# Recurrent stage of a two-block transformer kernel: the order of dense products, convolution taps and recurrence steps

## What was changed

A product that was done in four parts of six matmuls is now done in two parts of twelve, at eight named places of a tile; the other places hold no dense part. The taps stand at named places as well: fifteen beside the inverse and the steps behind it, and one behind each of the six states; what is left of the 31 is done, as before, at the last part of the next GLU half. The reciprocals of the two norms become list entries of their own (`kkinv`, `gninv`), later than the operation ahead of them.

```diff
 def tile_ahead(j):
-    k, r, v, g = (parts(what, 4) for what in (("rkv", j, 1), ("rkv", j, 0), ("rkv", j, 2), ("glu", j, 1)))
-    return (k + [("lw2", j)] + r[:2] + [("mix", j, 1), ("scan", j)] + r[2:] + [("la2", j)] + v[:2] + [("mix", j, 0), ("kk", j)]
-            + v[2:3] + [("lg2", j)] + v[3:] + [("kkss", j)] + g[:1] + [("mix", j, 2)] + g[1:2] + [("kkb", j)] + g[2:3] + [("bonus", j)]
-            + g[3:] + [("at", j)])
+    k, r, v, g = (parts(what, 2) for what in (("rkv", j, 1), ("rkv", j, 0), ("rkv", j, 2), ("glu", j, 1)))
+    return {("ip", 1): k[:1] + [("conv", 1)], ("iy", 1): k[1:] + [("lw2", j), ("conv", 3)],
+            ("iy", 2): r[:1] + [("mix", j, 1), ("conv", 3)], ("inv", 2): [("scan", j)],
+            ("iy", 3): r[1:] + [("la2", j), ("conv", 2)], ("inv", 3): [("mix", j, 0)],
+            ("iy", 4): v[:1] + [("kk", j)], ("inv", 4): [("lg2", j)], ("ip", 5): [("kkss", j)],
+            ("iy", 5): v[1:] + [("kkinv", j), ("conv", 2)], ("tav", 0): g[:1] + [("mix", j, 2), ("kkb", j), ("conv", 2)],
+            ("rr", 0): g[1:] + [("bonus", j), ("at", j), ("conv", 2)]}
+
+def gates_ahead():
+    dense = [f for m in range(GATES_IN) for f in parts(("gate2", m), 2)]
+    places = [("ip", 1), ("iy", 1), ("iy", 2), ("inv", 2), ("iy", 3), ("inv", 3), ("iy", 4), ("iy", 5), ("tav", 0), ("rr", 0)]
+    return {place: [f, ("conv", 2)] for place, f in zip(places, dense)}
...
-        ahead = tile_ahead(j + 1) if j + 1 < KT else [f for m in range(GATES_IN) for f in parts(("gate2", m), 4)]
+        ahead = tile_ahead(j + 1) if j + 1 < KT else gates_ahead()
...
-        def slot(taps):
-            got = [ahead.pop(0)] if ahead else []
-            while ahead and ahead[0][0] != "part":
-                got.append(ahead.pop(0))
-            return got + [("conv", j, taps)]
+        def behind(step, level=0):
+            return [(f[0], j, f[1]) if f[0] == "conv" else f for f in ahead.get((step, level), [])]
...
         out += [("akv", j, 0), ("akv", j, 1), ("inv", j, 1, 0), ("opv", j, 0), ("opv", j, 1)]
+        if j:
+            out.append(("gninv", j - 1))
         for lv in range(1, LEVELS + 1):
             out += [("ip", j, 0, lv), ("ip", j, 1, lv)]
             if lv == 1 and j:
                 out += [("gnb", j - 1), ("gnend", j - 1)]
-            out += slot(2)
-            out += [("iy", j, 0, lv), ("iy", j, 1, lv)] + slot(2)
+            out += behind("ip", lv)
+            out += [("iy", j, 0, lv), ("iy", j, 1, lv)] + behind("iy", lv)
...
             if lv < LEVELS:
-                out += [("inv", j, 0, lv), ("inv", j, 1, lv)] + slot(2)
-        out += [("tav", j, 0), ("tav", j, 1)] + slot(1) + [("rr", j, 0), ("rr", j, 1)] + slot(1)
+                out += [("inv", j, 0, lv), ("inv", j, 1, lv)] + behind("inv", lv)
+        out += [("tav", j, 0), ("tav", j, 1)] + behind("tav") + [("rr", j, 0), ("rr", j, 1)] + behind("rr")
         out += [("opa", j, 0), ("opa", j, 1)] + last[:1] + [("pt", j, 0), ("pt", j, 1)] + last[1:2] + [("qq", j, 0), ("qq", j, 1)]
-        out += ahead + ([("re", j + 1)] if j + 1 < KT else [])
+        out += [("re", j + 1)] if j + 1 < KT else []
         for c in range(1, NCK - 1):
-            out += [("st", j, c)] + last[1 + c:2 + c]
+            out += [("st", j, c), ("conv", j, 1)] + last[1 + c:2 + c]
...
                     emptied_by(dve.tensor_scalar(nrt[:, :], bank(f)[:, 0:2 * TT], KK_EPS * KK_EPS, None, ALU.max), f)
+                elif kind == "kkinv":
                     dve.wait_ge(kkroot_done, j + 1)
                     dve.reciprocal(nrt[:, :], nrt[:, :]).then_inc(nrm_ready, 1)
```

More of the change, by code:

```diff
@@ L147, in first_tile @@
             + [("xn", 0), ("scale", 1, 0), ("hidden", 0)] + last1 + [("xput", 0)] + [("lw2", 0), ("la2", 0)] + own1 + [("scan", 0), ("hidden", 1), ("kk", 0)]
-            + v + [("lg2", 0), ("kkss", 0), ("mix", 0, 2)] + g1 + [("kkb", 0)] + g0 + [("bonus", 0), ("at", 0), ("re", 0)])
+            + v + [("lg2", 0), ("kkss", 0), ("kkinv", 0), ("mix", 0, 2)] + g1 + [("kkb", 0)] + g0 + [("bonus", 0), ("at", 0), ("re", 0)])
 def rwkv_order():
@@ L181, in rwkv_order @@
             if lv < LEVELS:
-                out += [("inv", j, 0, lv), ("inv", j, 1, lv)] + slot(2)
-        out += [("tav", j, 0), ("tav", j, 1)] + slot(1) + [("rr", j, 0), ("rr", j, 1)] + slot(1)
+                out += [("inv", j, 0, lv), ("inv", j, 1, lv)] + behind("inv", lv)
+        out += [("tav", j, 0), ("tav", j, 1)] + behind("tav") + [("rr", j, 0), ("rr", j, 1)] + behind("rr")
         out += [("opa", j, 0), ("opa", j, 1)] + last[:1] + [("pt", j, 0), ("pt", j, 1)] + last[1:2] + [("qq", j, 0), ("qq", j, 1)]
-        out += ahead + ([("re", j + 1)] if j + 1 < KT else [])
+        out += [("re", j + 1)] if j + 1 < KT else []
         for c in range(1, NCK - 1):
-            out += [("st", j, c)] + last[1 + c:2 + c]
+            out += [("st", j, c), ("conv", j, 1)] + last[1 + c:2 + c]
         out.append(("ost", j))
     gates = [f for m in range(GATES_IN, 16) for f in parts(("gate2", m), 1)]
-    behind = [[("gnm", KT - 1)], [("gnv", KT - 1)], [("gnb", KT - 1), ("gnend", KT - 1)], [("aoput", KT - 1)], [("aoload", KT - 1)], []]
-    behind += [[("aosplit", k), ("aosplit", k + 1)] for k in range(0, KT, 2)]
+    then = [[("gnm", KT - 1)], [("gnv", KT - 1), ("gninv", KT - 1)], [("gnb", KT - 1), ("gnend", KT - 1)], [("aoput", KT - 1)], [("aoload", KT - 1)], []]
+    then += [[("aosplit", k), ("aosplit", k + 1)] for k in range(0, KT, 2)]
     for m, f in enumerate(gates):
-        out += [f] + (behind[m] if m < len(behind) else [])
+        out += [f] + (then[m] if m < len(then) else [])
     return out
@@ L2194, in _ @@
                     emptied_by(dve.tensor_scalar(gnt[:, :], bank(f)[:, 0:2 * TT], 1.0 / RN, GN_EPS, ALU.mult, ALU.add), f)
+                elif kind == "gninv":
                     dve.wait_ge(gnroot_done, j + 1)
```

## What the kernel has to compute

```python
proj = h @ w_in[l]                                   # r, k, v, GLU input, gates
rkv = rkv + (_token_shift(rkv) - rkv) * mu_rkv[l]
kk = _heads(k * k_k); kk = kk / jnp.maximum(jnp.linalg.norm(kk, axis=-1, keepdims=True), 1e-12)
# recurrence over tokens, per head of 64 (state S is 64 x 64)
sa = jnp.einsum('bhvk,bhk->bhv', S, -kk_t)
S = S * w_t[:, :, None, :] + sa[..., None] * (kk_t * a_t)[:, :, None, :] + v_t[..., None] * k_t[:, :, None, :]
o_t = jnp.einsum('bhvk,bhk->bhv', S, r_t)
...
u = glu_in[..., :D_CONV] * jax.nn.sigmoid(glu_in[..., D_CONV:])
u = conv(u, conv_w) + conv_b                         # depthwise, 31 taps in the past
u = silu(layernorm(u))
```

## Baseline

| | |
|---|---|
| time, median of 3 runs | 2250.59 us (2247.04 to 2252.44) |
| the profiled execution, its own time | 2251.5 us |
| its span | 2249.7 us |
| TensorE (PE) busy | 2103.1 us, 93% |
| VectorE (DVE) busy | 1188.6 us, 53% |
| ScalarE (ACT) busy | 800.9 us, 36% |
| GpSimd (POOL) busy | 736.3 us, 33% |
| mean granted TensorE clock | 0.971 of full speed |
| tap on VectorE (line 2005) | 240 in the span, mean 881 ns, 752 ns median |
| steady tile, from the same step to the next tile's | about 80.5 us |

### One profiled run, no edit

How to read it: one execution, slowest core, us unless ns; L and a number is a source line. 1 busy time by engine, 2 the same in 40 slices (tenths; PEclk the granted TensorE clock), 3 DMA queues, 4 the chain that set the end, 5 groups by cost and what they waited for, 6 DMA issues and landing times. The chain is left out here.

```text
span 2249.7 us, 34219 instructions
## 1 busy us (share of the span) xinstructions
PE 2103.1 (93%) x13936; PEld 1650.2 (73%) x13936; DVE 1188.6 (53%) x1963; ACT 800.9 (36%) x1292; POOL 736.3 (33%) x347
## 2 busy tenths in 40 slices
PE   6898989999999999988999999999999998999997
PEld 5775567887788888766777776676777787888885
DVE  6427775333652342738778668777813456523322
ACT  2336655223332232443333333333333434322321
POOL 0221021444344444542232133223223443444442
PEclk9989999999899999999999999999999999999998
DMA  7531011533232333231101111101122322233331
GB/s 263 187 128 38 30 47 66 175 116 95 70 98 94 94 96 97 82 106 41 34 32 46 34 34 45 43 29 44 44 85 98 122 94 76 93 94 98 99 95 57
DMA packets 51450, 186.51 MB, mean 83 GB/s; under 512 B 5728, under 2 KB 6880, under 8 KB 50784
## 3 DMA queue, kind: packets, MB, share of 16 engines
q1 hardware_dynamic: 47520, 174.49, 23.8%
q10 hardware_dynamic: 3776, 9.83, 1.2%
HBM read 178.01 MB, written 6.29 MB: 82 GB/s over the span
## 5 line engine op out<-in xcount | busy, mean ns | idle before, releaser
L680 POOL TENSOR_TENSOR wlo<-raw,whi 128x1024 fp32r<-128x1024 f32 x266 | 644.5, 2424 | 1337.8 <-ACT whi L1295 1337.7
L765 PE MATMUL psum<-ah,whi 128*128 128x512 f32 x1288 | 538.2, 418 | 26.5 <-POOL wlo L680 16.0
L766 PE MATMUL psum<-ah,whi 128*128 128x512 f32 x1288 | 512.0, 398 | 0.0
L767 PE MATMUL psum<-ah,wlo 128*128 128x512 f32 x1288 | 511.6, 397 | 0.0
L1295 ACT ACTIVATE whi<-raw 128x1024 fp32r<-128x1024 f32 x266 | 280.2, 1054 | 367.2 <-PE psum L767 304.0
L765 PEld LDWEIGHTS psum<-ah,whi 128*128 128x128 f32 x1288 | 247.5, 192 | 98.2 <-POOL wlo L680 26.1
L767 PEld LDWEIGHTS psum<-ah,wlo 128*128 128x128 f32 x1288 | 247.2, 192 | 54.3
L766 PEld LDWEIGHTS psum<-ah,whi 128*128 128x128 f32 x1288 | 248.3, 193 | 43.5 <-issue 0.2
L2005 DVE SCALAR_TENSOR_TENSOR x<-upad,vec,x 128x512 f32<-128x512 f32 x240 | 211.5, 881 | 5.2
L765 PE MATMUL psum<-hidden,whi 128*128 128x512 f32 x536 | 213.0, 397 | 0.0
L766 PE MATMUL psum<-hidden,whi 128*128 128x512 f32 x536 | 212.7, 397 | 0.0
(11 more groups left out here) (340 smaller groups left out, 2916.8 us busy)
## 6 DMA issues: line engine op xcount, KB each, us to landing
raw<-in_w SPq DMA_DIRECT2D x322, 512.0 KB, 3.5
x<-in_x SPq DMA_DIRECT2D x1, 2048.0 KB, 7.9
x_kept<-x ACTq DMA_DIRECT2D x1, 2048.0 KB, 9.7
ao_kept<-ao ACTq DMA_DIRECT2D x8, 256.0 KB, 2.0
aof<-ao_kept ACTq DMA_DIRECT2D x1, 2048.0 KB, 10.8
x<-x_kept ACTq DMA_DIRECT2D x1, 2048.0 KB, 8.4
out<-x SPq DMA_DIRECT2D x1, 2048.0 KB, 6.3
lwt<-in_lw ACTq DMA_DIRECT2D x8, 128.0 KB, 2.0
```

The lines of the kernel that those rows point to most:

```text
L680: pool.tensor_tensor(wlo[:, s % NHL, :], raw_of(SPLITS[s]), whi[:, s % NHL, :].bitcast(F32), ALU.subtract).then_inc(lo_done, 1)
L765: pe.matmul(dst, wh, h_, start=first, stop=False)
L766: pe.matmul(dst, wh, l_, start=False, stop=False)
L767: return pe.matmul(dst, wl, h_, start=False, stop=last)
```

## Expected

The prediction took TensorE to set the pace in the recurrent stage, idling some 5 of about 80.5 us a tile. With 3 us saved and 6 lost in seven tiles, less 3 in the last, it forecast 18 us slower: 2268 us, range 2245 to 2285.

## On the chip

The edit cost 2.5% of the run time.

| | before | after |
|---|---|---|
| time, median of 4 runs | 2248.82 us (2246.37 to 2252.44) | 2305.01 us (2304.0 to 2306.4) |
| ratio of the times, 95% interval | | 1.0249 (1.0231 to 1.0267) |
| span of the profiled execution | 2249.7 us | 2303.5 us |
| TensorE busy | 2103.1 us | 2122.3 us |
| VectorE busy | 1188.6 us | 1188.5 us |

The change made the kernel 2.5% slower. VectorE does the same work, and TensorE has the same 13936 matmuls, but is busy 19 us longer, at a lower mean clock.

A forecast was written before the change was run, and what follows sets the result against it.

The forecast's parts named there:

- VectorE starts 5.5 to 7 us late, TensorE loses some 6 us a tile, chain of states included: At a tile's end, eleven taps (8.3 us) and the gate product (0.7 us) delay emptying the next tile's first products.
- The chain of states: Six steps with a 0.75 us tap each, where VectorE idles 0.61 us: 0.15 to 0.2 us longer each, about 1.2 us.
- The slack of 1 us: At the next tile's first transposes: how late VectorE's emptying may come before TensorE loses time, put at 1 us.
- The changed order saves 3 us a tile: In the recurrent stage: 1.5 us from fewer part edges, 1.5 us from shorter waits in the inverse net of bare steps.
- fewer taps beside the inverse: With reciprocals not waiting for ScalarE, takes away part of a 2.7 us wait; 1.5 us counted after setting bare steps against it.
- The edges of the dense parts: Each dense part costs about 0.19 us at its edges; eight parts fewer save 1.5 us a tile.
- bare steps: Steps with no dense work to hide the emptying behind; set against the saving in the inverse, with no size of their own.
- The sum: Net about 3 us lost in each of seven tiles, less 3 us in the last: 18 us slower.
- The way to the other side: Bare steps wait for almost nothing, TensorE catches up: 8 us saved, 5 lost at the end, about 2232 us; chance of faster 0.18.

## Afterwards

### Why the prediction was wrong

It forecast 2268 us with a range up to 2285; measured were 2305 us, 2.5% more than before (ratio 1.0231 to 1.0267). The direction was right, and so was the cause named for it: the ten of 31 taps that the new places leave over, which VectorE does between the last state and the next tile's first emptying. The size was wrong. With nine of these ten taps left out and all else as changed, the kernel took 0.999 of the time before. That is the main cause of the slowdown, shown: the same kernel with them takes 1.0249.

**VectorE starts 5.5 to 7 us late, TensorE loses some 6 us a tile, chain of states included.** VectorE was 6.3 us late, within that: 9.48 us from the first of the taps to the first emptying, 3.19 before. (The prediction's 3.45 us for the latter is counted from the last state's operation, one row ahead of the tap.) Eleven taps took 8.63 us in a row. The chain of states became 1.1 us longer on VectorE, as forecast (7.28 us from TensorE's first state product to the last state's operation, 6.22 before), and TensorE's section of it 0.6 us (8.52, 7.88 before). But the tile's first section, from its first transposes to the first product of the inverse, grew by 8.7 us (20.71, 11.98 before), so with the chain 9.4 us were lost and not 6. This is the step that failed, by a term that it lacked: the granted clock, the share of full speed that TensorE is given. TensorE stood idle for 5.0 us and then did its small products at half clock: four transposes took 0.60 us ahead of the wait and 1.11 us behind it. With the wait filled by useless matmuls, the clock held at 1.00 through this section in one of seven tiles: the section took 18.28 us there, 6.3 us more than before, with all eleven taps ahead of it. With five of the ten leftover taps left out, the wait shrank by 3.9 us and the section by 6.4 us in the three tiles whose clock held. Both say the same: late start and half clock, 6.3 and 2.4, are the 8.7 us.

The slack of 1 us that the prediction granted TensorE was about 0.4: VectorE's 7.4 us (6.3 and 1.1) became 6.9 us of TensorE's at full clock (6.3 and 0.6). The prediction measured it at the transposes at 1501.10 us, which it took for the tile's first. The first begin at 1494.42, and the ones that had to wait after the change are those at 1499.04, which need the bank that `mr` empties:
```profile
1494.42 0.66 PE L1139 MATMUL psum<-eye_ones,arow 128*128 128x128 f32 x4
1499.04 0.60 PE L1139 MATMUL psum<-eye_ones,rkv 128*128 128x128 f32 x4
```

In VectorE's timeline each emptying stands behind the taps listed ahead of it, though the product had been ready for long. The Trainium skill, "TensorE: Matmul & The Clock Gate", section "Architectural detail: the array is 16× 32×32, not 1× 128×128", says that VectorE takes its queue strictly in order; the trace agrees: eleven taps in 8.63 us, and only then the gate product and the emptying.

**The changed order saves 3 us a tile.** It saved 1.2 us: the inverse and the steps behind it took 59.55 us where they took 60.71. The two causes that were named, fewer taps beside the inverse and fewer, longer dense parts, have opposite signs. With the taps alone moved the same sections took 57.2 us, so thinning out the taps gave 3.5 us; the dense parts, merged to twelve matmuls, cost 2.3 us on top (reciprocals moved as well). The edges of the dense parts, the gap that each leaves at its ends, were to save 1.5 us; TensorE's busy time in these sections fell by only 0.2 us through the merging (55.37 to 55.16), while its idle time rose from 1.88 to 4.39 us. TensorE now waits 20.8 us in the stage for ScalarE's emptying of `inv`, at bare steps, where no dense work stands between one small product and the next; these waits were neither there before nor with the taps alone moved. The prediction named the bare steps and put them too low.

**The sum.** Forecast were 3 us lost in each of seven tiles, less 3 us in one; a steady tile measured 88.78 us where it was 80.57, 8.2 us lost. The first tile, with no late start ahead of it, became 3.5 us shorter (77.28 us, 80.77 before), near the 3.

**The way to the other side** was that bare steps wait for almost nothing. With the taps put back at their old places and the dense parts as changed, the kernel took 1.0339 of the time before, its inverse 53 to 55 us a tile (46.5 before, 41.7 after the change): bare steps bear little VectorE work beside them. The 2232 us for this way do not follow from its terms either: 8 us saved and 5 lost in each of seven tiles, with 8 saved in one more, would be about 2222.

What stays open: why the clock falls in some tiles and not in others. With TensorE kept at work through the wait by 21 useless matmuls, the kernel took 2304.6 us; in six of seven tiles the clock fell a few us later instead. The nine taps were left out and not done elsewhere, so no run shows a place for them that costs nothing.

### What to carry to other kernels

When work is spread over places with a remainder "for later", count the remainder and look where it lands: ten leftover taps in front of the one operation that the critical engine waits for cost 8.7 us a tile, and all the rest of the order brought 1.2. Price a new idle stretch of TensorE at more than its length, from rows that show the work behind it at either level of the clock. Dense work and VectorE work at a step belong together: here a step stripped of its dense part had to be stripped of its VectorE filler too (1.0339 of the time before with the filler kept), and each half of such a change is to be timed alone.

### What the runs showed of the hardware that was not expected

- An idle stretch of 5.0 us was followed by about 11 us with the clock at 0.50 and then 0.63, though TensorE was busy all of that time, with small products. Only 2.4 us of that show in the tile's length; for the first 5.4 us VectorE was busy too (5.37 us) and set the pace.
- With that wait filled by dense matmuls the clock held at 1.00 for another 6.1 us, and was then at 0.64 over 4.7 us of small products. Keeping the array at work during the wait shifted the fall in six of seven tiles, and prevented it in this section in one.
- The clock also fell without a long wait. In the kernel before, the tile's first section took 13.5 us in two tiles, at a mean clock of 0.87 and with TensorE busy for 13.0 us of it, where it takes 11.98 us at 1.00:
```profile
1169.12:1182.62 13.50, 13.01 (x151) 10.58 (x147) 7.25 (x26) 7.55 (x13) 2.60 (x3) 0.87 0.01 2
```
